# Key stage of a hybrid attention and gMLP layer: row scaling moved from GpSimd to VectorE, later store of h, later load of x

**Profiler page.** The page is one execution under the profiler, slowest core; times in us unless marked ns, Lnnn a source line. Parts: engine busy times, 40 slices in busy tenths (PEclk is TensorE's granted clock), DMA queues, the critical chain, the costliest instruction groups (busy, mean ns, idle before and its releaser), DMA issues.

```text
span 4510.9 us, 56540 instructions; the slowest of 8 cores (4489.5 to 4510.9 us)
## 1 busy us (share of the span) xinstructions
PE 4183.8 (93%) x21631; PEld 1903.3 (42%) x21631; DVE 1307.8 (29%) x1734; ACT 1288.7 (29%) x1627; POOL 435.0 (10%) x405
## 2 busy tenths in 40 slices
PE   0367699999999999999999999999999999999999
PEld 0233334444444444444444444444444444444444
DVE  0155451356666665213310010002122401001101
ACT  1344254277777774111400000000110500000000
POOL 3377220000000000000000000000000000000000
PEclk9978899999999999999999999999999999999999
DMA  8645622283333335434643333758444553344561
GB/s 176 150 161 191 146 79 52 59 179 76 78 72 72 87 69 127 71 70 122 151 93 75 75 75 70 160 106 216 83 84 94 151 102 75 75 76 79 125 144 44
DMA packets 155174, 472.54 MB, mean 105 GB/s; under 512 B 46464, under 2 KB 76512, under 8 KB 112352
## 3 DMA queue, kind: packets, MB, share of 16 engines
q0 software_dynamic: 37872, 271.34, 33.5%
q1 hardware_dynamic: 117040, 197.60, 13.3%
HBM read 663.06 MB, written 76.60 MB: 164 GB/s over the span
## 4 chain that ended last, share of the span: by engine, by line
PE 88%; DMA 3%; DVE 2%; issue 2%; another core or an unknown queue 2%; ACT 2%; POOL 2%; DVEq 0%; ACTq 0%; SPq 0%; POOLq 0%
PE psum L1350 27%; PE psum L1305 14%; PE psum L1360 13%; PE psum L1050 5%; PE psum L1076 5%; PE psum L1053 5%; PE psum L1320 5%; PE psum L574 2%; PE psum L597 2%; POOL arena L358 1%; PE psum L521 1%; PE psum L499 1%; DMA arena<-w_md 1%; ACT arena L619 1%
## 5 line engine op out<-in xcount | busy, mean ns | idle before, releaser
L1350 PE MATMUL psum<-arena 128*128 128x512 bf16 x5632 | 1220.9, 380 | 16.5 <-DMA arena<-w_ff 16.4
L1350 PEld LDWEIGHTS psum<-arena 128*128 128x128 bf16 x5632 | 551.7, 98 | 683.4 <-issue 22.8
L1110 ACT ACTIVATE arena<-psum,arena 128x1024 bf16<-128x1024 f32 x544 | 654.1, 1204 | 176.5 <-PE psum L1053 145.4
L1305 PE MATMUL psum<-arena 128*128 128x512 bf16 x3072 | 663.8, 379 | 0.0
L1360 PE MATMUL psum<-arena 128*128 128x512 bf16 x2816 | 608.1, 379 | 0.0
L1305 PEld LDWEIGHTS psum<-arena 128*128 128x128 bf16 x3072 | 300.4, 98 | 362.3 <-issue 0.2
L1492 DVE TENSOR_TENSOR arena<-psum,arena 128x512 bf16<-128x512 f32 x176 | 121.7, 692 | 1105.9 <-PE psum L1350 1105.9
L1360 PEld LDWEIGHTS psum<-arena 128*128 128x128 bf16 x2816 | 275.5, 98 | 332.3
L1420 ACT ACTIVATE arena<-psum 128x512 bf16<-128x512 f32 x176 | 105.1, 597 | 1083.8 <-PE psum L1350 1083.8
L1261 POOL DMA_DIRECT2D arena<-w_ff x200 | 105.5, 528 | 2762.2 <-PE psum L1350 1183.9
L1050 PE MATMUL psum<-arena 128*128 128x512 bf16 x1088 | 325.8, 381 | 4.8 <-DVE arena L1131 4.4
(11 more groups left out here) (168 smaller groups left out, 2807.5 us busy)
## 6 DMA issues: line engine op xcount, KB each, us to landing
arena<-w_ff POOLq DMA_DIRECT2D x192, 1024.0 KB, 9.6
arena<-w_md POOLq DMA_DIRECT2D x48, 1024.0 KB, 14.3
arena<-xk SPq DMA_DIRECT2D x48, 1024.0 KB, 7.3
xn_s<-arena SPq DMA_DIRECT2D x16, 1024.0 KB, 5.2
arena<-xn_s SPq DMA_DIRECT2D x8, 2048.0 KB, 15.4
y<-arena SPq DMA_DIRECT2D x32, 512.0 KB, 10.3
arena<-w_fr POOLq DMA_DIRECT2D x12, 1024.0 KB, 20.4
V_s<-arena SPq DMA_DIRECT2D x34, 256.0 KB, 2.8
```

Source lines behind the costliest of these rows:

```text
L1110: e.activation(out=PT[n % 7], in_=ST[n % 2], func=AF.Exp, scale=rk[:, kt * H + blk // 2:kt * H + blk // 2 + 1], bias=small[:, 1:2]).then_i ...
L1305: j = e.matmul(pb, lhsT=wt[:, k, cc], rhs=src[:, k, hf * 512:(hf + 1) * 512], start=(k == 0), stop=(k == nk - 1))
L1350: j = e.matmul(pb, lhsT=wf[f_ // 2][i][:, k, cc], rhs=mgT[:, k, hf * 512:(hf + 1) * 512], start=(k == 0), stop=(k == 15))
```

**Timings so far.**

| | us |
|---|---|
| median of 3 runs | 4512.95 |
| lowest | 4510.29 |
| time of the profiled execution | 4512.47 |
| its span (slowest core) | 4510.9 |
| spans of the 8 cores | 4489.5 to 4510.9 |
| granted TensorE clock, mean of a core | 0.98 of full speed |

**Task.**

```python
ctx_h = _modulate(_rms(ctx, norm1_g[l]), sh1c, sc1c)
k_ctx, v_ctx = _mla_keys_values(ctx_h @ w_in[l][:, OFF_KVC:OFF_U], kv_norm_g[l], w_ukv[l], qk_norm_k[l])

h = _modulate(_rms(x, norm1_g[l]), sh1, sc1)      # h * (1 + scale) + shift
proj = h @ w_in[l]
q = _rope_tail(_mla_queries(proj[..., :OFF_KVC], q_norm_g[l], w_uq[l], qk_norm_q[l]), ang_r, ang_c)
k_lat, v_lat = _mla_keys_values(proj[..., OFF_KVC:OFF_U], kv_norm_g[l], w_ukv[l], qk_norm_k[l])
k_lat = _rope_tail(k_lat, ang_r, ang_c)
attn_o = _attention(q, jnp.concatenate([k_lat, k_ctx], axis=1), jnp.concatenate([v_lat, v_ctx], axis=1))
sgu_o = _sgu(proj[..., OFF_U:OFF_V], proj[..., OFF_V:OFF_GATE], ...)
x_new = x + g1 * _merge(attn_o, sgu_o, proj[..., OFF_GATE:], w_br_attn[l], w_br_sgu[l], w_out[l])
h2 = _modulate(_rms(x_new, norm2_g[l]), sh2, sc2)
x_new = x_new + g2 * _swiglu(h2, w_ffn_in[l], w_ffn_out[l])

def _rms(x, g):
    y = xf * lax.rsqrt(jnp.mean(xf * xf, axis=-1, keepdims=True) + EPS)
```

**Change tried.**

1. Scaling of the rows (`x_xs`) goes from GpSimd (`spread_x`) to VectorE (`scale_x`), in quarters 0, 3, 6, 9. GpSimd keeps the squares of the keys.
2. The norms on ScalarE go to quarters 2, 5, 8 and 11, those without a transposed group to be taken out; the first tile of each step is normed in quarter 11 of the step before. At the start, tiles 1 to 3 of step 1 are normed and scaled after the context's transposes are spread.
3. VectorE makes the compressed keys (`kvnT`) ahead of the other work of quarter 11, and the rotary part after the scaling.
4. h is stored in 16 parts of 512 KB beside query blocks 4 to 19, and no longer in whole steps of 2 MB at the head of key steps 5 to 8.
5. Rows from the third tile on are loaded only after panel 11 has landed; GpSimd issues panels 8 to 15 ahead of `wkv` and `wukv`, and waits for no row in between.

```diff
-        NORM_AT = {2: 0, 5: 1, 7: 2, 10: 3}
+        SCALE_AT = {0: 0, 3: 1, 6: 2, 9: 3}
+        NORM_AT = {2: 1, 5: 2, 8: 3}
...
# sp_front
-            for n in range(9):
+            load_x(0)
+            load_x(1)
+            e.wait_ge(*at("panel", "m", 11))
+            for n in range(2, 9):
                 load_x(n)
             load_cs(1, tb_of(1))
             for s in range(NS + 1):
-                if 5 <= s < NS:
-                    e.wait_ge(*at("k_hTa", s, 6))
-                    e.wait_ge(*at("k_hTd", s, 7))
-                    e.dma_start(out=hT_d[:, :, (s - 5) * 512:(s - 4) * 512].rearrange("j p t -> p j t"), in_=hT(s)).then_inc(*dma(6, "stored", "h", s))
...
-                    if q in NORM_AT and s + 2 < NS:
-                        load_x(xnum(s + 2, NORM_AT[q]) + 3)
+                    if q in SCALE_AT and s + 2 < NS:
+                        load_x(xnum(s + 2, SCALE_AT[q]) + 3)
...
-            for s in range(5, NS):
-                e.wait_ge(*at("stored", "h", s))
...
             for j in range(32):
...
+                if 4 <= j < 20:
+                    s, i = 5 + (j - 4) // 4, (j - 4) % 4
+                    if i == 0:
+                        e.wait_ge(*at("k_hTa", s, 6))
+                        e.wait_ge(*at("k_hTd", s, 7))
+                    e.dma_start(out=hT_d[i * 4:i * 4 + 4, :, (s - 5) * 512:(s - 4) * 512].rearrange("j p t -> p j t"),
+                                in_=hT(s)[:, i * 4:i * 4 + 4, :]).then_inc(*dma(6, "stored", "h", s, i))
...
# pool_front
+            for p in range(8, 16):
+                e.wait_ge(*at("m_mm", p - 8))
+                e.dma_start(out=mslot[p - 8], in_=w_md[p]).then_inc(*dma(p - 8, "panel", "m", p))
             e.dma_start(out=wkv.rearrange("p k n -> p (k n)"), in_=w_kv).then_inc(*dma(0, "k_wkv"))
             e.dma_start(out=wukv.rearrange("p k n -> p (k n)"), in_=w_ukv).then_inc(*dma(0, "k_wukv"))
-
-            def spread_x(s, a):
-                n = xnum(s, a)
-                e.wait_ge(*at("x_norm", "r", n))
-                e.tensor_scalar(out=xs[s % 2][:, a, :], in0=xt[n % 3], scalar1=stat[:, 40 + n % 8:41 + n % 8], scalar2=None, op0=ALU.mult).then_inc(*inc("x_xs", n))
-
-            for a in range(2):
-                spread_x(0, a)
-            for p in range(8, 16):
-                if p % 2 == 0:
-                    spread_x(1, (p - 8) // 2)
-                e.wait_ge(*at("m_mm", p - 8))
-                e.dma_start(out=mslot[p - 8], in_=w_md[p]).then_inc(*dma(p - 8, "panel", "m", p))
...
-                    if q in NORM_AT and s + 2 < NS:
-                        spread_x(s + 2, NORM_AT[q])
...
# act_front
-            for a in range(4):
-                norm(1, a)
+            norm(1, 0)
             for g in range(0, 8, 2):
                 spread(0, g)
+            for a in range(1, 4):
+                norm(1, a)
+            norm(2, 0)
...
                     if q in NORM_AT and s + 2 < NS:
                         norm(s + 2, NORM_AT[q])
+                    if q == 11 and s + 3 < NS:
+                        norm(s + 3, 0)
...
# dve_front
+            def scale_x(s, a):
+                n = xnum(s, a)
+                e.wait_ge(*at("x_norm", "r", n))
+                e.tensor_scalar(out=xs[s % 2][:, a, :], in0=xt[n % 3], scalar1=stat[:, 40 + n % 8:41 + n % 8], scalar2=None, op0=ALU.mult).then_inc(*inc("x_xs", n))
+
+            for a in range(2):
+                scale_x(0, a)
+            scale_x(1, 0)
             e.wait_ge(*at("m_mm", 15))
...
             for g in range(1, 8, 2):
                 spread(0, g)
+            for a in range(1, 4):
+                scale_x(1, a)
...
                 for q in range(12):
-                    for what, i in up_slice(s - 1, q):
-                        up(s - 1, what, i)
-                    g = turn_at(q)
-                    if g is not None and g % 2 and s + 1 < NS:
-                        spread(s + 1, g)
-                    if q == 1 and s:
-                        rope(s - 1)
                     if q == 11 and s < NS:
                         e.wait_ge(*at("k_ab", "abr", s))
...
+                    for what, i in up_slice(s - 1, q):
+                        up(s - 1, what, i)
+                    g = turn_at(q)
+                    if g is not None and g % 2 and s + 1 < NS:
+                        spread(s + 1, g)
+                    if q in SCALE_AT and s + 2 < NS:
+                        scale_x(s + 2, SCALE_AT[q])
+                    if q == 1 and s:
+                        rope(s - 1)
...
# sp_attn, before the first read of hT_d (pool_ffn waits for the same store)
+                    e.wait_ge(*at("stored", "h", NS - 1, 3))
```

More of the change, by code:

```diff
@@ L1249, in pool_ffn @@
         def pool_ffn(e):
-            e.wait_ge(*at("stored", "h", NS - 1))
+            e.wait_ge(*at("stored", "h", NS - 1, 3))
             e.wait_ge(*at("s_mm", 31))
```

**Forecast.** The prediction took the first 690 us to be bound by waits, with no engine full. Start 40, key steps 60, last step 20, less 5 for the queries, gave 115 us: 4,398 us, range 4,360 to 4,438 us.

**After the run.** Change in run time: -2.5%.

The changed kernel takes 0.9748 of the time of the one before (95% interval 0.973 to 0.9767): faster. Its profiled execution took 4400.04 us (before: 4512.47), with a span of 4398.3 us (before: 4510.9). The median of its four timed executions is 4461.36 us, because in two of them the cores of one die ran at a lower granted clock; the ratio and the experiments' times leave such executions out or go by a core of the other die.

The account below looks back on a forecast made before the run.

Parts of the forecast that it names:

- waits, not a full engine: First 690 us of 4,511: no engine is full there; the kernel is bound by waits.
- no change behind the first 690 us: After the first 690 us TensorE is busy nearly throughout and nothing is touched.
- The key steps: Seven key steps: 41.0 us each falls to 32 us without GpSimd's 5.43 us scaling, about 60 us gained.
- the hand-over between engines: Key steps: the hand-over between TensorE, VectorE and ScalarE limits a step to 32 us.
- The price of a scaling on VectorE: Key steps: at most twice 1.22 us per scaling, up to 9.8 us of VectorE work per step.
- the late transposes and the late sums of the keys: Key steps: GpSimd's scaling of 5.43 us delays the next transposes and the sums of the keys.
- The start: Before key step 0: most of the 39.6 us panel wait goes; step 0 begins about 40 us earlier.
- the amount given back: Start: key weights land last and three tiles must still be normed and scaled, giving back an unsized part.
- The last key step: Last key step: 32.2 us waiting for a store of keys; without the store of h, 20 us comes back.
- The queries: Query blocks: already losing 12.2 us to a store, they now carry 8 MB of h; may cost 5 us.

**Why the total came near, and which terms of the prediction were wrong.**

The main cause of the measured gain of 112.6 us is the shorter key step: 41.0 us before and 28.7 us after on the mean of five middle steps, 71.7 us over seven. Two parts of the change make it, of about equal worth: the row scaling leaves GpSimd for VectorE, and norms and scalings get new places in the order of the step. With the scaling alone moved to VectorE in the kernel before, a middle step took 34.4 us. In the changed kernel with the scaling put back on GpSimd it took 34.4 us, and with only norm and scaling put back in their old quarters 34.4 us again. With both parts it takes 28.7. With the compressed keys alone put back to the end of their quarter it took 27.6, so their place brings nothing.

**What bounds the kernel there.** The prediction said waits, not a full engine, and no change behind the first 690 us. The second held: from the gating branch to the end the two kernels take 3824.6 and 3825.6 us. The first held for 38.0 us of the 61.4 us gained in the five middle steps, the fall of TensorE's idle time. The other 23.4 us had no term: the same products took 144.2 us at a granted clock of 0.79 before and 120.8 us at 0.96 after. TensorE's rows of the kernel before show where its products are slow. The same pair, ahead of a wait of 4 us and behind it (start, length, the wait in brackets):

```profile
285.12 0.59 PE L433 MATMUL psum<-arena 128*128 128x512 bf16 x2
...
291.35 1.01 PE L433 MATMUL psum<-arena 128*128 128x512 bf16 x2 [3.97 <-DVE arena L804]
```

So a removed wait was worth more than its own length. That the clock rose because the waits were gone is read from these rows; no run held one and changed the other.

**The key steps, forecast from 41.0 to 32 us, worth 60 us.** The direction and the place were right; the size was not, and the reason given was half of it. The prediction put all of it on the scaling of 5.43 us leaving GpSimd, and limited the rest by the hand-over between engines. The runs show that the order decides how much this hand-over costs: with norm and scaling in their old quarters VectorE, in order, waited 3.2 us a step for a norm of its own quarter, and TensorE 2.5 us a step for compressed keys that stood behind the last scaling. In the new order VectorE waits 0.9 us a step for norms, and TensorE does not wait for the compressed keys. The diff showed this (norms in quarters 2, 5, 8 and 11, scalings in the next one), and the prediction gave it no term. It also counted seven steps alike; the last of them, in which no row is normed or scaled any more, took 27.2 us before and 27.0 us after. The price of a scaling on VectorE was bounded generously, at 2 x 1.22 us from a two-tensor operation; it measured 1.28 to 1.29 us where GpSimd was idle. The Trainium skill, page "VectorE: DVE Perf Modes", section on the perf-mode tier table, lets an fp32 operation with one tensor and a scalar in SBUF run at twice the rate of one with two tensors. The traces agree: 2,048 columns in 1.29 us against 1,024 in 1.22 us.

**How GpSimd's scaling cost time.** The prediction named both the late transposes and the late sums of the keys. The traces before show both, 11.8 us of waiting for scaled rows and 20.6 us for squares over five steps (who waits, for whom, us in total, times, longest):

```profile
PE psum L448 <- POOL arena L379: 20.6, 10, 3.4
PE psum L433 <- DVE arena L804: 19.8, 5, 4.0
PE psum L418 <- POOL arena L358: 11.8, 5, 2.4
```

Late rows are not needed for the loss: with the scaling on VectorE and unread work of about that length left on GpSimd, a middle step took 40.2 us, 9.5 us of it TensorE's wait for squares. A third way was not forecast. VectorE's operations on two SBUF tensors were stretched while GpSimd scaled. The rotary sum and the sum into the key roots, before:

```profile
287.46 3.02 DVE L819 TENSOR_TENSOR arena<-arena 64x512 bf16<-64x512 f32 x1
...
316.43 2.87 DVE L829 TENSOR_TENSOR arena<-arena 128x32 f32<-128x32 f32 x1
```

and after:

```profile
280.10 0.19 DVE L834 TENSOR_TENSOR arena<-arena 128x32 f32<-128x32 f32 x1
...
287.76 0.68 DVE L824 TENSOR_TENSOR arena<-arena 64x512 bf16<-64x512 f32 x1
```

That is 5.0 us of VectorE's time a step (3.02 + 2.87 - 0.68 - 0.19). The part of the rotary sum reached TensorE. The wait of 3.97 us above ended with the cast right behind this sum. In the kernel with the scaling back on GpSimd but in the new quarters, the sum came late in a scaling and took 0.68 us, and the same wait was 1.63 us: 2.3 us less, as much as the sum was shorter. That kernel had no wait for scaled rows either, but 23.2 us for squares over five steps. So the new order takes away the late rows and the stretched sum, and only the move takes away the late squares. Whether the stretch of the other sum reached TensorE was not isolated.

**The start, forecast 40 us, measured 26.3.** The mechanism was right: the wait for the ninth weight panel, which GpSimd had issued behind its scalings, fell from 39.6 to 4.0 us. But the last panel came only 35.3 us earlier, already less than the forecast, and the amount given back was set too low. The last three panels, which come beside the rows released after panel 11, are 9.1 to 9.3 us apart, against 6.4 to 7.0 us for the four ahead of them, and step 0 then waits 10.5 us for the key weights, now last in the queue. Between the start of step 0 and the first sum of rotary keys, a stretch for which the prediction had no term, 9.3 us come back: it took 34.7 us before and 25.4 us after. With the scaling put back on GpSimd it took 39.5 us, so the scaling on GpSimd slows this stretch too.

**The last key step, forecast 20 us, measured 4.2.** This step of the reasoning failed. The prediction split the wait of 32.2 us for a store of keys between the query weights and the store of h, and gave h most of it. With the stores of h back in the key steps and all else changed, the last step took 49.4 us and not 42.7, so h was worth 6.7 us there. What stays is a wait of 22.2 us. The DMA view of the kernel after between 364 and 396 us shows what the store waits beside:

```profile
q0 software_dynamic: 576, 4.19, 76.3%
arena<-w_fr POOLq DMA_DIRECT2D x4, 1024.0 KB, 19.9
V_s<-arena SPq DMA_DIRECT2D x3, 256.0 KB, 16.7
```

(Columns of the queue `q0`, whose 4.19 MB are the four loads of `w_fr`: packets, MB, share of the 16 engines; of the issues: count, KB each, median us to landing.) The query weights (`w_fr`) take 76% of the engines and a store of 256 KB takes 16.7 us to land. That they are the cause is read from this view; a kernel that loads them at another time was not run.

**The queries, forecast a loss of 5 us.** They lost nothing: the stretch from the end of the last key step to the gating branch took 161.4 us before and 159.2 us after, and the longest wait for a query store went from 12.2 to 11.7 us, with 8 MB of h stored beside them.

**The sum.** 40 + 60 + 20 - 5 = 115 us was forecast; by the same stretches it was 26.3 + 71.7 + 4.2 + 2.1, with 9.3 for the stretch without a term and -1.1 for the rest, 112.6 us. So 4,398 us stands beside the 4400.04 us of the profiled execution by luck: the gains of the start and of the last step were put 13.7 and 15.8 us too high, and those of the key steps, of the queries and of the stretch without a term 11.7, 7.1 and 9.3 us too low. The agreement says little for the reasoning behind the single terms. The median of all four executions, 4461.36 us, lies above the stated range of 4,360 to 4,438 us.

**What to carry to other kernels.**

An engine that works in order is paid for by what stands behind its long operation, not only by who waits for the operation's result: look at its short operations, and at who waits for those. When work moves to another engine, look again at where its producer and the work behind it stand; here new places for both, with the norm a quarter ahead of its scaling, were worth nearly as much as the move (34.4 to 28.7 us a step). The run that undid this moved norm and scaling together, so how much the spacing alone is worth was not measured. When waits of TensorE go, expect its products to get shorter too: that was 23.4 of 61.4 us. And when two transfers share a wait, take the one out in a run before you give it a share: the 2 MB store looked like most of a 32 us wait and was worth 7 us.

**What the runs showed of the hardware.**

An operation of VectorE on two SBUF tensors took 3.02 us and not 0.68 us when it began 1.2 us into a scaling of GpSimd's, and a scaling on VectorE took 2.11 us and not 1.28 us beside a square of GpSimd's. The Trainium skill, page "SBUF — State Buffer", section on the two separate sides of SBUF, names a port pair that the two engines share under an exclusive lock, so that the later one blocks until the other's instruction is over. The traces agree on who is hit: a cast from PSUM that began 0.32 us into a scaling (302.00 against 301.68 us) kept its 0.69 us. They agree on the length only if GpSimd's instruction is over before its recorded end:

```profile
286.23 5.44 POOL L358 TENSOR_SCALAR arena<-arena 128x2048 bf16<-128x2048 f32 x1
```

The scaling is recorded to 291.67 us, and the sum that began at 287.46 us was over at 290.48 us. Less its own 0.68 us, that sum ran as if it had been let go 3.6 us after the scaling's start. The sum into the key roots (2.87 us, begun 0.89 us into a scaling, 0.19 us by itself) gives 3.6 us as well. And the sum that began 4.6 us into a scaling, in the kernel with the scaling back on GpSimd in the new quarters, took its plain 0.68 us. So a scaling of 5.44 us stood in VectorE's way for about 3.6 us, an estimate from these rows. Whether GpSimd's records run long or the ports come free early, the traces cannot tell.
